# HGRN scores of x: keys and queries decayed in place on VectorE, weights joined on ScalarE, no GpSimd work in the stage

## What was changed

Keys, and queries times the first decay, stand in one tile `hx_x` of four parts (forward keys, two query parts, backward keys), and are multiplied in place at each level by the products at the block ends (`hx_ends`, half as many at each level). The multiplication of 1024 elements by VectorE waits for the level before to have been scored. ScalarE then copies the two kinds of keys, block by block in turn, into `hx_w` (two buffers), which TensorE loads as weights; it reads the queries from `hx_x` by a strided pattern. At level 8 both come straight from `hx_x`. GpSimd no longer takes part: gating and low part of the output go to VectorE, the reciprocal is cut in two. `w_lo` of a slab is made one level step later, the half slabs are spread otherwise, and of the three early output slabs only one stays within the last pair; two are begun after it.

```diff
-        hx_kqk = [sb(f"hx_kqk{n}", [P, 3, 2, T]) for n in range(2)]
-        hx_rp = [sb(f"hx_rp{n}", [P, 4, 2, T]) for n in range(2)]
+        hx_x = [sb(f"hx_x{n}", [P, 4, 2, T]) for n in range(2)]
+        hx_e = [sb(f"hx_e{n}", [P, 2, 2, T]) for n in range(2)]
+        hx_q = [sb(f"hx_q{n}", [P, 2, T]) for n in range(2)]
         hx_g = [sb(f"hx_g{n}", [P, 2, T]) for n in range(2)]
+        hx_w = [sb(f"hx_w{n}", [P, 2, T]) for n in range(2)]
...
-        hx_wu = [sb(f"hx_wu{n}", [P, 2, 2, T]) for n in range(2)]
         hx_a = sb("hx_a", [P, 2, TT, T])
+        hx_ends = sb("hx_ends", [P, 4 * T])
...
-        HX_HALVES = [2, 2, 2, 2, 2, 2, 1, 1, 1, 1]
+        HX_HALVES = [2, 2, 1, 2, 1, 2, 2, 1, 2, 1]
         HX_LAST = 9
         HX_TAKEN_V, HX_TAKEN_A = 6, 3
-        HX_EARLY = {6: 0, 7: 1, 8: 2}
+        HX_EARLY = 3
+        KF_AT, QB_AT, QF_AT, KB_AT = (n * 2 * T for n in range(4))
...
+        def hx_sides(x, left, right, m):
+
+            full = x[:]
+            return bass.AP(tensor=full.tensor, offset=full.offset + left,
+                           ap=[full.ap[0], [2 * m, P // (2 * m)], [right - left + m, 2], [1, m]])
+
         def hx_score_pe(pe, pair, l):
-            bank, wu, q = psum[4 + l % 2], hx_wu[l % 2], hx_kqk[pair % 2][:, 1, :, :]
-            pe.wait_ge(hx_wu_f, 10 * pair + l + 1)
+            bank, x = psum[4 + l % 2], hx_x[pair % 2]
+            pe.wait_ge(hx_made, 10 * pair + l + 1)
             if l == 0:
                 pe.wait_ge(*freed_by(hx_tile_of(pair, "q")))
-            else:
-                pe.wait_ge(hx_wu_b, 9 * pair + l)
+            elif l <= 7:
+                pe.wait_ge(hx_joined, 7 * pair + l)
             if 2 <= l <= 7:
                 pe.wait_ge(hx_taken_v, HX_TAKEN_V * pair + l - 1)
             if l == 8:
                 pe.wait_ge(hx_taken_a, HX_TAKEN_A * pair + 1)
             for n in range(2):
                 for c in range(TT):
-                    to = 1 - c if l == 8 else c
-                    u = q[:, n, c * P:(c + 1) * P] if l == 0 else wu[:, 1, n, to * P:(to + 1) * P]
-                    mm = pe.matmul(bank[:, (2 * n + c) * P:(2 * n + c + 1) * P], wu[:, 0, n, c * P:(c + 1) * P], u,
-                                   start=True, stop=True)
+                    at, tok = n * T + c * P, slice(c * P, (c + 1) * P)
+                    w = hx_w[l % 2][:, n, tok]
+                    if l == 0:
+                        u = hx_q[pair % 2][:, n, tok]
+                    elif l == 8:
+                        w = x[:, 3 if c else 0, n, tok]
+                        u = x[:, 1 if c else 2, n, (1 - c) * P:(2 - c) * P]
+                    else:
+                        m = STEPS[l - 1]
+                        u = hx_sides(x, QB_AT + at, QF_AT + at, m)
+                    mm = pe.matmul(bank[:, (2 * n + c) * P:(2 * n + c + 1) * P], w, u, start=True, stop=True)
...
-                    pe.matmul(o, hg_s[:, h, d, :], hx_wu[HX_LAST % 2][:, d, n, :], start=n == 0 and d == 0, stop=False,
+                    pe.matmul(o, hg_s[:, h, d, :], hx_x[pair % 2][:, 2 - d, n, :], start=n == 0 and d == 0, stop=False,
...
-                    if p == HG_PAIRS and step in HX_EARLY:
-                        hg_out_part_pe(pe, HX_EARLY[step], 0, KD - 2)
+                    if p == HG_PAIRS and step == 8:
+                        hg_out_part_pe(pe, 0, 0, KD - 2)
...
-            for j in range(len(HX_EARLY)):
+            for j in range(1, HX_EARLY):
+                hg_out_part_pe(pe, j, 0, KD - 2)
+            for j in range(HX_EARLY):
                 hg_out_part_pe(pe, j, KD - 2, KD)
-            for j in range(len(HX_EARLY), KD):
+            for j in range(HX_EARLY, KD):
                 hg_out_part_pe(pe, j, 0, KD)
...
         def hx_level_dve(dve, pair, l):
-            kqk, rp, wu = hx_kqk[pair % 2], hx_rp[pair % 2], hx_wu[l % 2]
+
+            x, e = hx_x[pair % 2], hx_e[pair % 2]
             if l == 0:
                 dve.wait_ge(f_ready, 2 * HG_HEADS + 4 * (pair + 1))
+                dve.wait_ge(*freed_by(hx_tile_of(pair, "q")))
                 if pair == 0:
                     dve.wait_ge(state_done, HG_HEADS)
                 else:
                     dve.wait_ge(hx_scored, 9 * pair)
-                dve.memset(rp[:, 0, :, :], 1.0).then_inc(hx_ones_f, 1)
-                dve.tensor_tensor(wu[:, 0, :, :], kqk[:, 0, :, :], kqk[:, 2, :, :], ALU.add).then_inc(hx_wu_f, 1)
+                dve.tensor_tensor(hx_w[0][:], x[:, 0, :, :], x[:, 3, :, :], ALU.add).then_inc(hx_made, 1)
+                dve.tensor_tensor(x[:, 1:3, :, :], hx_q[pair % 2][:].unsqueeze(1).to_broadcast([P, 2, 2, T]),
+                                  e[:, 1::-1, :, :], ALU.mult).then_inc(hx_made, 1)
                 return
             if l == 1:
-                dve.wait_ge(hx_ones_f, pair + 1)
-                dve.wait_ge(*freed_by(hx_tile_of(pair, "q")))
-                if pair:
-                    dve.wait_ge(hx_pv, pair)
-            else:
-                m = STEPS[l - 2]
-                near = two(rp, 0, SIZE + m, m)
-                dve.tensor_tensor(near, near, edges(rp, SIZE + 2 * m - 1, -m, m), ALU.mult).then_inc(hx_run_f, 1)
-                dve.wait_ge(hx_run_f, 8 * pair + l - 1)
-                dve.wait_ge(hx_scored, 9 * pair + l - 1)
-            if l == HX_LAST:
-                dve.tensor_tensor(wu[:, 0, :, :], kqk[:, 1, :, :], rp[:, 1, :, :], ALU.mult).then_inc(hx_wu_f, 1)
                 return
-            m = STEPS[l - 1]
-            dve.tensor_tensor(two(wu, 0, SIZE + m, m), two(kqk, 0, SIZE + m, m), two(rp, 0, SIZE + m, m), ALU.mult)\
-                .then_inc(hx_wu_f, 1)
-
-        def hx_level_pool(pool, pair, l):
-            kqk, rp, wu = hx_kqk[pair % 2], hx_rp[pair % 2], hx_wu[l % 2]
-            if l == 1:
-                pool.wait_ge(hx_ones_b, pair + 1)
-                pool.wait_ge(*freed_by(hx_tile_of(pair, "q")))
-                if pair:
-                    pool.wait_ge(hx_pv, pair)
-            else:
-                m = STEPS[l - 2]
-                near = two(rp, 3 * SIZE + m, -SIZE - m, m)
-                pool.wait_ge(hx_wu_b, 9 * pair + l - 1)
-                pool.tensor_tensor(near, near, edges(rp, 2 * SIZE, m, m), ALU.mult).then_inc(hx_run_b, 1)
-                pool.wait_ge(hx_run_b, 8 * pair + l - 1)
-                pool.wait_ge(hx_scored, 9 * pair + l - 1)
-            if l == HX_LAST:
-                pool.tensor_tensor(wu[:, 1, :, :], kqk[:, 1, :, :], rp[:, 2, :, :], ALU.mult).then_inc(hx_wu_b, 1)
-                return
-            m = STEPS[l - 1]
-            pool.tensor_tensor(two(wu, SIZE, m - SIZE, m), two(kqk, SIZE, SIZE + m, m), two(rp, 2 * SIZE, SIZE + m, m),
-                               ALU.mult).then_inc(hx_wu_b, 1)
+            m = STEPS[l - 2]
+            blocks = 4 * T // (2 * m)
+            full, ends_ = x[:], e[:] if m == 1 else hx_ends[:, 4 * T - 4 * T // (m // 2):4 * T]
+            out_ = bass.AP(tensor=full.tensor, offset=full.offset, ap=[full.ap[0], [4 * T + m, 2], [2 * m, blocks], [1, m]])
+            by = bass.AP(tensor=ends_.tensor, offset=ends_.offset + 1, ap=[ends_.ap[0], [-1, 2], [2, blocks], [0, m]])
+            dve.wait_ge(hx_scored, 9 * pair + l)
+            dve.wait_ge(hx_made, 10 * pair + l)
+            if m > 1:
+                dve.wait_ge(hx_ended, 7 * pair + l - 2)
+            dve.tensor_tensor(out_, out_, by, ALU.mult).then_inc(hx_made, 1)
+            if l < HX_LAST:
+                at = 4 * T - 4 * T // m
+                left, right = (bass.AP(tensor=ends_.tensor, offset=ends_.offset + k, ap=[ends_.ap[0], [2, blocks]])
+                               for k in range(2))
+                dve.tensor_tensor(hx_ends[:, at:at + blocks], left, right, ALU.mult).then_inc(hx_ended, 1)
...
+        def hx_inv_dve(dve, pair, n):
+            if n == 0:
+                dve.wait_ge(lin_rms, pair + 1)
+            dve.reciprocal(hx_inv[:, n, :], hx_root[:, n, :]).then_inc(hx_inverted, 1)
...
         def hgx_dve(dve):
             dve.wait_ge(con_in, 32)
+            used = []
             for p in range(HG_PAIRS + 1):
                 for step, halves in enumerate(hx_fill(p)):
                     if p:
                         hx_level_dve(dve, p - 1, step)
                         if 1 <= step <= HX_TAKEN_V:
                             hx_take_dve(dve, p - 1, step - 1)
-                    if p >= 2 and step == 2:
+                    if p >= 2 and step in (2, 3):
+                        hx_inv_dve(dve, p - 2, step - 2)
+                    if p >= 2 and step == 4:
                         hx_out_dve(dve, p - 2)
-                    for k, half in halves:
-                        if half:
-                            split_lo(dve, hx_slab(k)[0] + AHEAD)
+                    if p >= 2 and step == 5:
+                        hx_gate_dve(dve, p - 2)
+                    if p >= 2 and step == 7:
+                        hx_lo_dve(dve, p - 2)
+                    for k in used:
```

(94 more changed lines are left out.)

## What the kernel has to compute

```python
def step(S, inp):                      # chunk_scan, one direction
    qc, kc, gc, vc = inp
    b = jnp.cumsum(gc, axis=2)         # gc = log f
    ...
    o_inter = jnp.einsum('bhck,bhkv->bhcv', qc * jnp.exp(b), S)
    diff = jnp.where(tri[:, :, None], b[:, :, :, None, :] - b[:, :, None, :, :], -jnp.inf)
    a = jnp.einsum('bhtk,bhsk,bhtsk->bhts', qc, kc, jnp.exp(diff))
    return S_new, o_inter + jnp.einsum('bhts,bhsv->bhtv', a, vc)

f = lb + (1.0 - lb) * jax.nn.sigmoid(fl)     # key k = 1 - f
ox_f, _ = chunk_scan(qx, kxf, gxf, vx, sc_f, True)
ox_b, _ = chunk_scan(flip(qx), flip(kxb), flip(gxb), flip(vx), sc_b, True)
yx = (rms_norm(ox_f + flip(ox_b), o_gain) * silu(gate)) @ w_out
```

## Where the time went without the edit

| | before |
|---|---|
| time, median of 3 runs | 2694.71 us (2693.79 to 2696.62) |
| profiled execution: its time, its span | 2696.1 us, 2694.3 us |
| busy: PE, VectorE, ScalarE, GpSimd | 92%, 65%, 53%, 10% |
| mean granted TensorE clock | 0.951 |
| the touched stage, 940 to 1190 us: PE, VectorE, ScalarE, GpSimd busy | 188.1, 176.9, 102.3, 126.7 us |
| its mean granted clock, DMA share | 0.88, 0.24 |
| the chain that ended last, whole span: PE, VectorE, ScalarE | 81%, 9%, 5% |
| `w_lo` subtraction of 128x1024 (L463), mean in the whole span | 1221 ns x730 |
| one slab matmul (L472 to L474) in the chain of waits, at full clock and at half | 0.12 us, 0.21 us |

### Profiler output for the unedited kernel

The page is one execution under the profiler, slowest core; times in us unless marked ns, Lnnn a source line. Parts: engine busy times, 40 slices in busy tenths (PEclk is TensorE's granted clock), DMA queues, the critical chain, the costliest instruction groups (busy, mean ns, idle before and its releaser), DMA issues.

```text
span 2694.3 us, 48971 instructions
## 1 busy us (share of the span) xinstructions
PE 2484.7 (92%) x19596; PEld 2339.4 (87%) x19596; DVE 1757.8 (65%) x2528; ACT 1423.8 (53%) x2261; POOL 269.3 (10%) x192
## 2 busy tenths in 40 slices
PE   5798998999999978679999989999999998998999
PEld 2674677999999977679999978989999998898999
DVE  6876755766766667867666554676666655566765
ACT  6465654765754744347555435455545543444553
POOL 2340000000001045620000000000000010000000
PEclk8998988999999998889999978999999998899999
DMA  7664412556555522125555622445565562245554
GB/s 293 229 240 171 141 63 95 187 183 209 199 189 175 170 95 91 66 78 190 202 202 193 208 99 71 172 157 172 193 205 195 191 214 79 87 157 172 174 200 141
DMA packets 114365, 441.09 MB, mean 164 GB/s; under 512 B 6832, under 2 KB 7856, under 8 KB 113712
## 3 DMA queue, kind: packets, MB, share of 16 engines
q1 hardware_dynamic: 114224, 439.15, 47.4%
HBM read 438.07 MB, written 1.05 MB: 163 GB/s over the span
## 4 chain that ended last, share of the span: by engine, by line
PE 81%; DVE 9%; ACT 5%; issue 3%; DMA 2%; POOL 1%; SPq 0%; ACTq 0%; DVEq 0%; POOLq 0%
PE bank L472 23%; PE bank L474 22%; PE bank L473 22%; PE bank L1223 3%; DVE w_lo L463 2%; PE bank L1238 2%; DMA raw<-in_ada 2%; ACT w_hi L454 1%; PE bank L1225 1%; PE bank L1246 1%; PE bank L1500 1%; DVE hx_rp L1599 1%; PE bank L568 1%; PE bank L1915 1%; PE bank L569 1%
## 5 line engine op out<-in xcount | busy, mean ns | idle before, releaser
L463 DVE TENSOR_TENSOR w_lo<-raw,w_hi 128x1024 fp32r<-128x1024 f32 (+2 forms) x730 | 886.8, 1221 | 515.5 <-ACT w_hi L454 514.0
L472 PE MATMUL bank<-h_hi,w_hi 128*128 128x256 f32 x3808 | 1090.7, 286 | 43.4 <-DVE h_lo L729 14.9
L473 PE MATMUL bank<-h_lo,w_hi 128*128 128x256 f32 x3808 | 1070.2, 281 | 0.0
L474 PE MATMUL bank<-h_hi,w_lo 128*128 128x256 f32 x3808 | 1069.6, 281 | 0.0
L454 ACT ACTIVATE w_hi<-raw 128x1024 fp32r<-128x1024 f32 (+2 forms) x730 | 746.0, 1029 | 398.9 <-PE bank L474 393.3
L472 PEld LDWEIGHTS bank<-h_hi,w_hi 128*128 128x128 f32 x3808 | 732.8, 192 | 56.1 <-issue 29.3
L473 PEld LDWEIGHTS bank<-h_lo,w_hi 128*128 128x128 f32 x3808 | 734.2, 193 | 1.3 <-issue 0.7
L474 PEld LDWEIGHTS bank<-h_hi,w_lo 128*128 128x128 f32 x3808 | 733.2, 193 | 0.0
L472 PE MATMUL bank<-act_hi,w_hi 128*128 128x256 f32 x1232 | 340.4, 276 | 0.0
L474 PE MATMUL bank<-act_hi,w_lo 128*128 128x256 f32 x1232 | 340.1, 276 | 0.0
L473 PE MATMUL bank<-act_lo,w_hi 128*128 128x256 f32 x1232 | 340.0, 276 | 0.0
(11 more groups left out here) (290 smaller groups left out, 3287.9 us busy)
## 6 DMA issues: line engine op xcount, KB each, us to landing
raw<-in_b_up SPq DMA_DIRECT2D x88, 1024.0 KB, 4.9
raw<-in_up SPq DMA_DIRECT2D x66, 1024.0 KB, 4.9
raw<-in_ada SPq DMA_DIRECT2D x48, 1024.0 KB, 5.0
raw<-in_b_down SPq DMA_DIRECT2D x48, 1024.0 KB, 4.9
raw<-in_down SPq DMA_DIRECT2D x36, 1024.0 KB, 4.9
raw<-in_hg_x SPq DMA_DIRECT2D x16, 1024.0 KB, 4.9
raw<-in_b_gla SPq DMA_DIRECT2D x16, 1024.0 KB, 4.9
raw<-in_b_ga SPq DMA_DIRECT2D x16, 1024.0 KB, 4.9
```

The costliest lines, as they stand in the source:

```text
L463: dve.tensor_tensor(w_lo[k % RING][:, 0:width], raw[p % RAW][:, place, 0:width], w_hi[k % RING][:, 0:width], ALU.subtract).then_inc(lo_rea ...
L472: pe.matmul(out_ap, a_hi, b_hi, start=start, stop=False)
L473: pe.matmul(out_ap, a_hi, b_lo, start=False, stop=False)
L474: return pe.matmul(out_ap, a_lo, b_hi, start=False, stop=stop)
```

## On the chip

New time over old: 0.984, so faster.

The kernel after takes 2650.57 us (median of 4 runs, 2647.6 to 2654.43) where the kernel before takes 2694.25 us: a ratio of 0.984, 95% interval 0.9824 to 0.9855, some 43.7 us less. The profiled execution took 2651.87 us, its span is 2650.1 us.

A forecast was written before the change was run, and what follows sets the result against it. The prediction took TensorE's score matmuls, waiting 47.8 us for VectorE's operands slowed by GpSimd, as the bound. Gains of 3, 5, 5, 13 and 2 us make 28 us, giving 2667 us, range 2651 to 2684 us.

The forecast's parts named there:

- That GpSimd slows VectorE: In the level products: GpSimd working beside VectorE makes the same 128x512 product take 1448 ns in the median, 680 ns at best.
- VectorE's new work: Per level one 1024-element product (1.2 us) and a block-end product (0.1 to 0.7 us); VectorE falls from 38 to 30 us a pair.
- The first three pairs: Pairs of about 51 us would take 44 to 46 us, gaining 3, 5 and 5 us.
- The count of TensorE's waits: Within a pair, waits where half slabs do not cover the product, copy and handovers: 5 us a pair.
- The last pair: Bare chain of ten steps of 3.0 to 4.0 us, about 38 us for 51: 13 us gained.
- the handover: Between a level's scores and the next: product (1.2 us), ScalarE's copy (0.6 us) and handovers, some 2.1 us.
- the moved slabs: Two output slabs moved behind the last pair fill some of the wait for normalising there: 2 us gained.

## Afterwards

### Why the prediction was right in its direction and short in its size

**The main cause.** TensorE waited for VectorE's products, and the change took away two things that delayed them: GpSimd working beside VectorE, and a subtraction, queued ahead of the product, that waited for ScalarE. With GpSimd's level products left out of the kernel before (nobody made them, and TensorE read VectorE's half of the operands twice) it took 2671.2 us for 2695.6 us; with only the low parts of the weights one level step later, 2678.8 us; with both, 2647.4 us for 2696.1 us, which is the time of the kernel after (2650.6 us). Undoing one of them in the kernel after brings most of the time back: 2685.0 us with the low parts in the same step again, 2685.3 us with unused GpSimd products beside it, though these were a heavier load than GpSimd's before (128.8 us of products, 105 us before). The time was gained on TensorE: its score matmuls waited 22.7 us where they had waited 47.8 us, and a higher granted clock came on top.

**That GpSimd slows VectorE: right.** The prediction read it from VectorE's 128x512 product, 680 ns at best and 1448 ns in the median. With GpSimd working but TensorE not waiting for it within a pair, the kernel before stayed at 2696.4 us, ratio 1.0003; without its level products it fell by 24.4 us. So GpSimd cost by its presence and not by its results.

**VectorE's new work: right.** One product of 1024 elements at an estimated 1.2 us took 1.22 us, the product of block ends 0.24 us in the mean (0.1 to 0.7 us had been said), a full pair 30.6 us of VectorE's time (about 30 had been said). The Trainium skill ("VectorE: DVE Perf Modes", the section on the TRN2 errata) gives (N+151)/0.96 ns for an fp32 addition of two tensors; an estimate by it is 691 ns and 1224 ns for 512 and 1024 elements. This case's traces agree for products, with 692 and 1226 ns, for block patterns too.

**The missed cause.** The row of the subtraction that makes the low parts (`w_lo`) said it: 58.0 us of idle time before it, released by ScalarE's `w_hi`. The prediction took only the duration from that row, 1492 ns. Idle time on an engine that has room often costs nothing, but here it stood in the queue ahead of the product that TensorE was waiting for. The prediction gave no price to the later low parts, and they gave 16.7 us alone.

**The first three pairs: the term that was too small.** Gains of 3, 5 and 5 us had been forecast, from pairs that would take 44 to 46 us; 13.7, 13.1 and 13.1 us were measured. The count of TensorE's waits was good: 5 us a pair had been said, and the four waits of a full pair come to 4.3 us (1.30, 0.46, 1.74 and 0.77 us before its scores). Wrong was what they were added to. The sum kept TensorE's 41 us of busy time, which had been read at a granted clock of 0.87 to 0.90. With the waits gone the clock stood at 1.00, and the 283 matmuls of a full pair were busy for 36.1 us: 36.1 and 4.3 make the 40.4 us that were measured. The first pair is shorter still, which the sum left out: 241 matmuls, 28.9 us of busy time and 2.9 us of waits, 31.8 us. And a full pair before took 53.5 us, not 51: the stretches had been cut evenly, not at the ends of pairs.

**The last pair: the term that was too large.** A gain of 13 us had been forecast, 1.6 us was measured. The stretch of 51 us that was read as the last pair began 8 us before the output product of the pair ahead of it; the last pair itself took 42.0 us. After, it takes 40.4 us, where 38 us had been said (ten steps of 3.0 to 4.0 us, each waiting for the one before). TensorE's waits there in the kernel after:

```profile
1099.49 2.05 PE L1514 MATMUL bank<-hx_x,hx_w 128*128 128x128 f32 x8 [2.02 <-DVE hx_x L1603]
1103.56 2.05 PE L1514 MATMUL bank<-hx_x,hx_w 128*128 128x128 f32 x8 [2.02 <-DVE hx_x L1603]
```

VectorE's product between the two, and ScalarE's copy:

```profile
1101.57 1.22 DVE L1603 TENSOR_TENSOR hx_x<-hx_x,hx_ends 128x1024 f32<-128x1024 f32 x1 [1.50 <-PE bank L1514]
```

```profile
1102.83 0.63 ACT L1747 ACTIVATE hx_w<-hx_x 128x512 f32<-128x512 f32 x1 [3.44 <-DVE hx_x L1603]
```

A level is the bare chain: the scores end at 1101.54 us, the product runs from 1101.57, the copy from 1102.83, the next scores from 1103.56 us. So the handover took 2.02 us, and 2.1 us had been said. But TensorE stands for half of the time, and the granted clock is at its lower level, 1.2 GHz (0.50 from 1095.5 to 1107.6 us, 0.75 in the mean of the pair): the eight score matmuls take 2.05 us where they take about 1.05 us at the upper level, in the full pairs. That makes a level of 4.07 us. Before, TensorE had two more output slabs to fill this pair with. Moved behind it, they fill a wait there: 2.8 us were gained for 2 us forecast, as the time from the last pair's output product to the last tile of the output projection went from 31.5 to 28.7 us; the moved slabs alone were not tried. The kernel before with both parts keeps them in the pair, with half of the operands unmade, and its last pair takes 37.7 us. Whether the kernel after could keep them wasn't tried: they need the output of the pair before it, which VectorE now finishes only in step 7.

**The sum.** 28 us had been forecast and 43.7 us came; the time is 0.4 us below the lower end of the stated range (2651 to 2684 us). That the sum came this close is in part luck: its three terms for the first pairs were too small by 27 us together, the one for the last pair too large by 11 us.

**What stays open.** What the new spread of half slabs, the cut reciprocal and the in-place form give by themselves was not measured. They may also cost something: without GpSimd's work and with the low parts in the same step, the kernel before (half of the operands unmade) took 2671.2 us and the kernel after 2685.0 us, and their score matmuls waited 34.9 and 43.4 us. Which part of the new form costs this was not tried; that nothing is made ahead in it would fit. The kernel before with both parts reaches the time of the kernel after without the new form, but with half of the operands unmade. By an estimate from the rows, VectorE would need 1.4 us more a level to make them in the old form (two 128x512 products of 692 ns), 11 us in a pair of eight such levels, more than the 10 us by which it is idle in a full pair after. So the in-place form, one product of 1.22 us for both directions, is likely what lets the kernel do without GpSimd; this was argued, not shown.

### What to carry to other kernels

An engine with room in its busy share can still set the time by the order of its queue: look at what stands ahead of the instruction that the bottleneck waits for, and move work that waits for a third engine behind it, as far as the buffers allow. Before splitting elementwise work between VectorE and GpSimd, compare the shortest and the median duration of the same VectorE instruction; where they lie a factor of two apart, GpSimd may take more than it gives. When waits of TensorE are priced, cut stretches at the real ends of an iteration, and price its own work at the clock that the new schedule will be granted, which in this case was worth about as much as the waits that remained (41 us of busy time became 36.1 us, 4.3 us of waits remained).

### What the runs showed of the hardware

GpSimd's presence doesn't slow all of VectorE's work alike. With unused GpSimd products of two SBUF tensors beside the kernel after, VectorE's products of two SBUF tensors went from 1216 to 1781 ns (1024 elements) and from 238 to 1088 ns (the small ones of block ends), whereas the predicated copy from PSUM (735 and 726 ns) and the reciprocal of one SBUF tensor (1735 and 1730 ns) kept their durations. The small product lost about 0.85 us, the large one 0.57 us: what is lost is not in proportion to the elements, which looks like waiting for a turn, not like sharing of a bandwidth; no run was made to tell the two apart. In the same run VectorE starts a product just before GpSimd starts four in a row, and keeps its full speed; the reciprocal, in the midst of them, keeps it too (start us, us; VectorE's rows, then GpSimd's):

```profile
1012.43 1.23 DVE L1604 TENSOR_TENSOR hx_x<-hx_x,hx_e 128x1024 f32<-128x1024 f32 x1 [2.51 <-PE bank L1515]
...
1015.89 1.73 DVE L1654 RECIPROCAL h_fp<-h_fp 128x256 f32<-128x256 f32 x1
```

```profile
1012.48 7.63 POOL L1763 TENSOR_TENSOR c_wide<-con 128x512 fp32r<-128x512 f32 x4 [1.40 <-PE bank L1515]
```

In the kernel before, one product that came second can be followed (GpSimd's row, then VectorE's):

```profile
1027.01 2.18 POOL L1682 TENSOR_TENSOR h_fp<-h_fp,hx_g 128x512 f32<-128x512 f32 x1 [6.02 <-DVE h_fp L1676]
```

```profile
1027.98 1.75 DVE L1599 TENSOR_TENSOR hx_rp<-hx_rp 128x512 f32<-128x512 f32 x1
```

GpSimd's product ends at 1029.19 us, VectorE's at 1029.73 us, 0.5 us later, though it started at 1027.98 us and takes 0.69 us when GpSimd is idle. On which instructions are touched, the Trainium skill ("GPSIMD Engine Reference", section "Key points") says that GpSimd shares its SBUF interfaces with VectorE, and that the contention is with VectorE instructions in a two-port mode or with two SBUF inputs. The split by kind of instruction above agrees with it.
